# Placing each weight's rounding and rest by a time model of ScalarE and VectorE

### What does this kernel compute?

```python
u = rmsnorm(h, norm_mix_g)
qa, ka, va, qr, kr, vr, gr_out, g_a, g_r = split(u @ w_in)
# attention, 8 heads: two maps of 64 dims each, causal, ALiBi
a = softmax(s[0]) - lam * softmax(s[1]);  y_da = rmsnorm(a @ va) * g * (1 - lam_init)
# retention, 4 heads, qk 256, v 512, decay gamma ** distance
y_ret = head_rms((qr @ kr.T * decay) @ vr) * silu(gr_out)
h = h + (sigmoid(g_a) * (y_da @ w_proj_da) + sigmoid(g_r) * (y_ret @ w_proj_ret)) @ w_out
h = h + square(relu(rmsnorm(h, norm_mlp_g) @ w_up)) @ w_down
out = rmsnorm(h, final_norm_g)[16:]
```

### What was edited?

Each of the two engines gets a queue with a clock. `scalar_work` and `vector_work` list how long an engine's own work at a step takes and when it can begin; `Queue.put` walks through them and places a rounding (960 ns) or a rest (1150 ns) in a gap, or ahead of own work where the tile would be late. A rest may now stand at another step than its rounding everywhere, and may be put in another order. P is rounded during the key steps of heads 4 and 5, which stand in the plan within the turns of heads 2 and 3, and its high part moves to three cells of the ring of weights. Token tiles are loaded after other steps, and the places where they will land hold weights until then. What is computed stays the same.

```diff
-TOKENS_AFTER = {("gate", 2, 6): (0,), ("gate", 3, 3): (1,), ("gate", 3, 7): (2,),
-                **{("retV", d, 1): (d + 3,) for d in range(KT - 3)}}
+TOKENS_AFTER = {("gate", 3, 2): (0,), ("gate", 3, 7): (1,), **{("retV", d, 1): (d + 2,) for d in range(KT - 2)}}
+TOKENS_BEHIND = {**{d: ("K", DA_HEADS - 1, d // 2) for d in range(3)}, 3: ("T", DA_HEADS - 1), 4: ("retU", 0),
+                 **{d: ("retV", d - 5, 1) for d in range(5, KT)}}
 STREAM, FIRST_USE, LAST_USE = [], {}, {}
 
 
@@ -181,15 +182,86 @@
 
...
-TRANSFER_NS, LATENCY_NS = 1600, 2400
-TOKENS_NS = 12000
-SPLIT_NS, LOW_NS = 4500, 3000
-X_SLACK_NS = 5500
-early_ns = lambda tile: 12000 if tile[0] in ("gate", "retV") else 40000
-
-
-
-URGENT = ("S", "T")
+TRANSFER_NS, LATENCY_NS = 1620, 2100
+FIRST_TRANSFER_NS, TOKENS_NS = -8700, {("K", 0): 1, ("K", 1): 8}
+SCALAR_NS, VECTOR_NS, HAND_NS, OVER_NS = 960, 1150, 150, 300
+early_ns = lambda tile: {"gate": 14000, "retV": 14000, "x": 20000}.get(tile[0], 40000)
+
+
+def scalar_work(s):
+
+    kind = s[0]
...
+    if kind == "T":
+        return 0, 3400 if s[1] + 2 < DA_HEADS else 1250
+    return {"bcast": (0, 4700), "qrT": (0, 1100), "tT": (0, 1150), "qaT": (0, 2300), "S": (1550, 1350),
+            "retU": (0, 700), "yrT": (0, 600), "daU": (0, 700), "ydT": (0, 700), "mT": (0, 600), "uT": (0, 1250),
+            "fT": (0, 600)}.get(kind)
+
+
+def vector_work(s):
+
+    kind = s[0]
...
+    return {"stats": (0, 5900), "bcast": (1300, 1250), "qrT": (600, 1400), "tT": (600, 1400), "score": (0, 700),
+            "qaT": (1100, 2700), "T": (0, 1050), "retU": (700, 700), "yrT": (600, 650), "daU": (0, 700),
+            "ydT": (700, 700), "wd half": (0, 1350), "mT": (600, 650), "wo half": (0, 700), "uT": (350, 1100),
+            "fT": (600, 650)}.get(kind)
+
+
+P_FIRST = ("K", 4, 0)
+P_SPLIT_AT = {("K", 4, 1): [(0, 2)], ("K", 4, 3): [(2, 4)], ("K", 5, 1): [(4, LAST_BLOCK), (BLOCKS, 9)]}
+A_SPLIT_AT = {("retU", d + 1): js for d, js in enumerate(((0,), (1,), (2,), (3,), (4, 5), (6,), (8,)))}
+SCALAR_FIRST = {**dict.fromkeys(P_SPLIT_AT, 900), ("K", 5, 1): 1400, **dict.fromkeys(A_SPLIT_AT, 800),
+                ("T", DA_HEADS - 1): 1050, ("retU", 3): 4500, ("qr", 4): 1050, ("qa", 3): 200, ("qa", 4): 2150}
+VECTOR_FIRST = {**dict.fromkeys(P_SPLIT_AT, 1100), ("K", 5, 1): 1700, **dict.fromkeys(A_SPLIT_AT, 900),
+                ("T", DA_HEADS - 1): 1200, ("wr", 9): 5200, ("qr", 2): 2000, ("qa", 1): 3700, ("qa", 3): 1400,
+                ("qa", 5): 2500}
+
+
+class Queue:
+
+    def __init__(self, work, first, begin):
+        self.own = []
+        for i, s in enumerate(PLAN):
+            if s in first:
+                self.own.append((BEGIN[i], first[s], i))
+            if work(s):
+                after, ns = work(s)
+                self.own.append((BEGIN[i + 1] + after, ns, i))
+        self.now, self.last = begin, -1
+
+    def put(self, earliest, ns, latest, least, most):
+
+        while True:
+            release, own_ns, step = self.own[0] if self.own else (math.inf, 0, len(PLAN))
+            start = max(self.now, earliest)
+            waits = max(self.now, release) + own_ns
+            if step >= most or step >= least and (start + ns <= release + OVER_NS or waits > latest and start < waits):
+                break
+            self.now, self.last = waits, step
+            self.own.pop(0)
+        self.now = start + ns
+        under_way = int(np.searchsorted(BEGIN, start, side="right")) - 1
+        return start, max(min(under_way, step, most), self.last + 1, least)
 
 
 def place_tiles(cells):
@@ -198,9 +270,10 @@
     ends = [STEP[closes] if closes else len(PLAN) for _, _, closes, *_ in cells]
     used = [False] * len(cells)
     raw_cell, hi_cell, behind, hi_behind, first = {}, {}, {}, {}, {}
-    at, low_at = {}, {}
-    last, queue = 0, 0
-    ahead = lambda step, ns: int(np.searchsorted(BEGIN, BEGIN[step] - ns))
+    split_at, low_at = {}, {}
+    scalar, vector = Queue(scalar_work, SCALAR_FIRST, 12500), Queue(vector_work, VECTOR_FIRST, 20000)
+    freed_at = lambda n: BEGIN[free[n] + 1] if free[n] >= 0 else -20000
+    queue = FIRST_TRANSFER_NS
 
     def take(tile, n, freed):
 
@@ -208,41 +281,48 @@
+    due, most_of, later, most = {}, {}, math.inf, len(PLAN)
+    for tile in reversed(STREAM):
+        if not is_plain(tile):
+            step = STEP["retU", tile[1]] if tile[0] == "x" else FIRST_USE[tile]
+            later, most = min(BEGIN[step], later - VECTOR_NS), min(step, most)
+            due[tile], most_of[tile] = later, most
     for tile in STREAM:
         fits = [n for n in range(len(cells)) if tile in LAST_USE and LAST_USE[tile] < ends[n] and free[n] < FIRST_USE[tile]]
         if tile[0] == "x":
-
-            behind[tile] = STEP[("K", DA_HEADS - 1, tile[1] // 2)]
-            latest, needed = ahead(STEP["retU", tile[1]], SPLIT_NS), ahead(STEP["retU", tile[1]], LOW_NS)
+            behind[tile] = STEP[TOKENS_BEHIND[tile[1]]]
+            use = BEGIN[STEP["retU", tile[1]]]
         else:
             n = min(fits, key=lambda n: (free[n], ends[n], n))
             fits.remove(n)
             raw_cell[tile] = n
             take(tile, n, behind)
-            latest, needed = ahead(FIRST_USE[tile], SPLIT_NS), ahead(FIRST_USE[tile], LOW_NS)
-        begun = behind[tile]
-        queue = max(queue, BEGIN[begun + 1] if begun >= 0 else 0) + TRANSFER_NS
-        if tile == ("K", 1):
-            queue += TOKENS_NS
+            use = BEGIN[FIRST_USE[tile]]
+        queue = max(queue, BEGIN[behind[tile] + 1] if behind[tile] >= 0 else queue) + TRANSFER_NS
+        landed = queue + LATENCY_NS
+        queue += TOKENS_NS.get(tile, 0) * TRANSFER_NS
         if is_plain(tile):
             continue
-        landed = int(np.searchsorted(BEGIN, queue + LATENCY_NS + (X_SLACK_NS if tile[0] == "x" else 0)))
-        at[tile] = max(min(landed, latest), begun + 1)
+        wish = max(landed, use - early_ns(tile))
+        if tile in TOKENS_NS:
+            n = min(fits, key=lambda n: (free[n], n))
+            hi_cell[tile], split_at[tile], low_at[tile] = n, (0, landed), (0, landed)
+            take(tile, n, hi_behind)
+            continue
+        least, most = 0, most_of[tile]
         if tile[0] != "x":
-            at[tile] = max(at[tile], min(ahead(FIRST_USE[tile], early_ns(tile)), latest), last)
-        while PLAN[at[tile]][0] in URGENT and at[tile] < latest:
-            at[tile] += 1
-        if tile[0] != "x":
-            ready = [n for n in fits if free[n] < at[tile]]
-            n = max(ready, key=lambda n: (free[n], -ends[n], -n)) if ready else min(fits, key=lambda n: (free[n], n))
-            at[tile] = last = max(at[tile], free[n] + 1)
+            wish = max(wish, min(freed_at(n) for n in fits))
+            at_wish = [n for n in fits if freed_at(n) <= wish]
+            n = max(at_wish, key=lambda n: (free[n], -ends[n], -n))
             hi_cell[tile] = n
             take(tile, n, hi_behind)
-            assert at[tile] <= FIRST_USE[tile], tile
-        low_at[tile] = at[tile]
-        while (PLAN[low_at[tile]][0] in URGENT or PLAN[low_at[tile] - 1][0] == "T") and low_at[tile] < needed:
-            low_at[tile] += 1
-    return raw_cell, hi_cell, behind, hi_behind, first, at, low_at
+            least = hi_behind[tile] + 1
+        start, step = scalar.put(wish, SCALAR_NS, due[tile] - 3000, least, most)
+        split_at[tile] = step, start
+        start, step = vector.put(start + SCALAR_NS + HAND_NS, VECTOR_NS, due[tile] - 1400, step, most)
+        low_at[tile] = step, start
+        assert tile[0] == "x" or step <= FIRST_USE[tile], (tile, PLAN[step], start, use, split_at[tile], vector.last)
+    return raw_cell, hi_cell, behind, hi_behind, first, split_at, low_at
 
 
 SIGNALS = {
...
+        cells += [(ring + D * n, *span) for n in range(5, 8) for span in ((None, P_FIRST), (("retU", KT - 1), None))]
         cells += [(a_at + D * n, None, ("t", 3, 1)) for n in range(2)]
         cells += [(a_at + 4 * D, None, ("T", 0)), (a_at + 3 * D, ("t", 3, 1), ("T", 0))]
         cells += [(r_at, None, ("qr", KT - 1)), (r_at, ("qrT",), ("score", 0)), (r_at + D, None, ("t", 0, 1)),
...
-        cells += [(w_at + D * n, ("S", 6, 1), ("S", 7, 1)) for n in range(2)]
+        cells += [(w_at + D * n, ("S", 6 + n // 2, 1), ("yrT", 0)) for n in range(3)]
         cells += [(w_at + 4 * PITCH, ("S", 6, 1), ("retU", 0), "k_lo", DA_HEADS),
                   (hi_at, ("S", 6, 1), ("retU", 1), "k_lo", DA_HEADS),
                   (hi_at + DA_AT[2], ("T", 7), ("retV", 1, 0)), (hi_at + DA_AT[4], ("S", 7, 1), ("retV", 3, 0)),
                   (hi_at + DA_AT[8], ("S", 7, 1), ("retV", 5, 0))]
+        cells += [(x_at + (2 * d + n) * PITCH, ("K", DA_HEADS - 1, d // 2), PLAN[STEP[TOKENS_BEHIND[d]] + 1])
+                  for d in range(3, KT) for n in range(2)]
         cells += [(meta_at, ("retU", 0), None), (xo_at + D, ("T", 7), None), (xo_at, ("daU", KT - 1), None)]
```

(64 more changed lines are left out.)

### What did one profiled run look like?

How to read it: one execution, slowest core, us unless ns; L and a number is a source line. 1 busy time by engine, 2 the same in 40 slices (tenths; PEclk the granted TensorE clock), 3 DMA queues, 4 the chain that set the end, 5 groups by cost and what they waited for, 6 DMA issues and landing times.

```text
span 598.3 us, 7140 instructions; the slowest of 8 cores (592.8 to 598.3 us)
## 1 busy us (share of the span) xinstructions
PE 549.1 (92%) x2730; PEld 460.2 (77%) x2730; DVE 394.3 (66%) x521; ACT 321.0 (54%) x417; POOL 0.2 (0%) x4
## 2 busy tenths in 40 slices
PE   2997867998999999999779999999998989999994
PEld 1985646896689778977558888888887767888883
DVE  3988775036437657766789684722627988989893
ACT  4855577105243534463679875413416656867770
POOL 0000000000000000000000000000000000000000
PEclk9997889899599999999789999999999889999998
DMA  7998805005510221025596527384428999999930
GB/s 231 330 332 284 255 28 174 0 1 148 169 62 10 107 106 70 1 72 210 182 317 231 176 71 259 111 320 156 138 73 263 323 345 317 326 342 323 333 135 35
DMA packets 30386, 110.18 MB, mean 184 GB/s; under 512 B 3504, under 2 KB 3760, under 8 KB 30224
## 3 DMA queue, kind: packets, MB, share of 16 engines
q1 hardware_dynamic: 30352, 109.72, 55.1%
HBM read 109.19 MB, written 0.52 MB: 183 GB/s over the span
## 4 chain that ended last, share of the span: by engine, by line
PE 78%; DVE 12%; issue 4%; ACT 3%; DMA 2%; SPq 0%; DVEq 0%; ACTq 0%
PE psum L583 22%; PE psum L584 22%; PE psum L585 22%; DVE w_lo L571 4%; PE psum L699 3%; PE psum L698 3%; PE psum L801 2%; PE psum L607 2%; DMA xt_raw<-in_xt 2%; PE psum L705 1%; DVE ks L1202 1%; ACT w_hi L945 1%; PE psum L723 1%; DVE z L1283 1%; PE psum L719 0%
## 5 line engine op out<-in xcount | busy, mean ns | idle before, releaser
L571 DVE TENSOR_TENSOR w_lo<-w_raw,w_hi 128x1024 fp32r<-128x1024 f32 x176 | 209.1, 1221 | 49.0 <-ACT w_hi L945 46.5
L945 ACT ACTIVATE w_hi<-w_raw 128x1024 fp32r<-128x1024 f32 x176 | 179.9, 1054 | 86.4 <-PE psum L585 75.7
L583 PE MATMUL psum<-xt_hi,w_hi 128*128 128x348 f32 x192 | 63.4, 330 | 11.9 <-DVE xt_lo L1210 11.8
L584 PE MATMUL psum<-xt_lo,w_hi 128*128 128x348 f32 x192 | 62.5, 326 | 0.0
L585 PE MATMUL psum<-xt_hi,w_lo 128*128 128x348 f32 x192 | 62.4, 325 | 0.0
L583 PE MATMUL psum<-w_hi,xo_hi 128*128 128x512 f32 x96 | 44.3, 462 | 9.0 <-DVE w_lo L571 7.8
L583 PEld LDWEIGHTS psum<-xt_hi,w_hi 128*128 128x128 f32 x192 | 36.9, 192 | 13.3 <-issue 12.6
L1283 DVE CUSTOM_DVE_ANT_0 z<-psum,bias 128x1044 f32<-128x1044 f32 x16 | 19.9, 1245 | 35.2 <-PE psum L699 35.2
L584 PE MATMUL psum<-w_lo,xo_hi 128*128 128x512 f32 x96 | 41.9, 436 | 0.0
L585 PE MATMUL psum<-w_hi,xo_lo 128*128 128x512 f32 x96 | 41.6, 433 | 0.0
L1010 ACT ACTIVATE z<-z,few 128x1044 f32<-128x1044 f32 x16 | 18.7, 1168 | 38.2 <-DVE few L1288 38.2
(11 more groups left out here) (205 smaller groups left out, 1136.1 us busy)
## 6 DMA issues: line engine op xcount, KB each, us to landing
w_raw<-in_w SPq DMA_DIRECT2D x184, 512.0 KB, 11.0
xt_raw<-in_xt SPq DMA_DIRECT2D x8, 522.0 KB, 12.3
x_raw<-in_w SPq DMA_DIRECT2D x8, 512.0 KB, 6.4
decay<-in_decay SPq DMA_DIRECT2D x1, 1504.0 KB, 8.2
bias<-in_dist SPq DMA_DIRECT2D x1, 522.0 KB, 3.5
xo_raw<-in_xo SPq DMA_DIRECT2D x1, 512.0 KB, 17.6
x_res<-in_x_own SPq DMA_DIRECT2D x1, 512.0 KB, 15.1
g_fin<-in_g_fin SPq DMA_DIRECT2D x1, 512.0 KB, 5.9
```

The costliest lines, as they stand in the source:

```text
L571: return engine.tensor_tensor(lo[:, :], raw[:, 0:lo.shape[-1]], hi[:, :].bitcast(F32), ALU.subtract)
L583: nc.tensor.matmul(out, st_hi, mv_hi, start=first, stop=False)
L584: nc.tensor.matmul(out, st_hi, mv_lo, start=False, stop=False)
L945: return nc.scalar.activation(dst, src, func, scale=scale)
```

### How fast was the old version?

| | us |
|---|---|
| median of three runs | 599.09 (596.51 to 599.95) |
| profiled execution, its own time | 600.08 |
| span of its slowest core (core 1) | 598.3 |
| spans of the other cores | 592.8 to 595.5 |
| TensorE busy, of the span | 549.1 (92%) |
| VectorE busy | 394.3 (66%) |
| ScalarE busy | 321.0 (54%) |
| share of TensorE in the chain that ended last | 78% |
| mean granted clock of core 1, of the others | 0.953, 0.964 to 0.976 |

### What was predicted before the run?

TensorE was taken to bound the kernel, busy for 549.1 of 598.3 us. The sum 599.1 - 4 - 2 - 1 = 592.1 us, plus half a microsecond for worse placements, gave 592.6 us, range 587.5 to 599.5.

### Did it help?

New time over old: 1.018, so slower.

| | before | after |
|---|---|---|
| median, us | 599.52 (596.51 to 601.43) | 610.98 (607.56 to 611.83) |
| mean of the 8 cores' spans, over the runs | 594.1 | 602.0 |
| slowest core's span, over the runs | 597.2 | 608.6 |
| mean granted clock | 0.966 | 0.956 |

The kernel became slower, by a ratio of 1.018 (95% interval 1.0142 to 1.0217). The forecast was 592.6 us with a range up to 599.5. The slowest core lost 11.4 us, the mean core 7.9. Medians are of all executions, while the ratios, and the spans and clocks in this table (17 executions before, 4 after), leave out those that the chip ran in a slower state, which it sometimes enters whatever the kernel.

What follows compares the result with a forecast made beforehand.

Steps and rivals of the forecast that it cites:

- Roundings moved inside stretches where TensorE never waits bring nothing.: Wherever TensorE never waits in the old trace: moving roundings there was counted as no gain, with no term in the sum.
- One us back from the granted clock: Stretches 45 to 90 and 270 to 315 us: less idle time leaves the clock higher, 1 us of a 13 us shortfall.
- Four us from heads 6 and 7: Stretch 270 to 315 us: moving P's roundings and rests away removes about 4 of 6.2 us of TensorE's idle time.
- Two us from the start: Stretch 45 to 90 us, TensorE idle for 11.2 us: the queue model only reorders weights among remaining chains, 2 us gained.
- Heads 2 to 5 at no cost: P's work goes to the keys of heads 4 and 5, where TensorE hardly rests; no cost was counted.
- The other side: Fixed engine order: a rounding placed too early holds all behind it; three new 3.0 us waits, 604 us; slower 0.11.

### Why was the prediction wrong?

The main cause of the measured outcome: in the P times tokens stage the queue model put the rests of the weights behind work of VectorE that waits for the current step's end, and TensorE waited for them. In that stage, from `retU` 0 to `retU` 5 (its first five steps), the mean core took 42.2 us where it had taken 31.2. With eight of these rests put back ahead of that work and nothing else touched, the changed kernel took 599.60 us in place of 610.98; with eleven rests put late in the old kernel, that one took 616.77 in place of 599.66. The root is one number in the model: with work that an engine does at the start of a step booked one step earlier, the changed kernel took 597.95 us.

Point by point:

- **"Roundings moved inside stretches where TensorE never waits bring nothing."** This is the step that failed: it put at nothing a term that cost 11.0 us, as it looked only at waits that were there to be removed. The P times tokens stage had no wait for weights in the old trace because its rests were done four to eight steps ahead; the new places left none to two. VectorE's own work of the step before stood in front of them: it waits for ScalarE's 6.4 us of table loads, sigmoids and silu, and then for the end of TensorE's step. The trace of before showed the danger: VectorE idle for 5.74 us in this stage at no cost.
- **One us back from the granted clock**, as TensorE would idle less. It took more instead. In this stage no core had been below full clock before; after, TensorE's busy time for the same matmuls grew from 30.3 to 34.6 us on the mean core, and its idle time from 0.8 to 7.7. So about 4 of the 11.0 us are the clock, and 7 the waits themselves.
- **Four us from heads 6 and 7, by taking P's roundings and rests away from there.** The two waits for weights there, 5.3 us, did go, but not through P: with P rounded at head 7 again they stayed away, and the two heads took 37.8 us. The trace of before could have told, as both waits (core 1) were over before P's first rounding began at 309.3:

```profile
288.29 0.50 PE L583 MATMUL psum<-w_hi,xo_hi 128*128 128x512 f32 x1 [2.33 <-DVE w_lo L571]
...
308.90 0.50 PE L583 MATMUL psum<-w_hi,xo_hi 128*128 128x512 f32 x1 [2.99 <-DVE w_lo L571]
```

  The two heads took 38.1 us after 38.8, so 0.7 was won in place of 4. TensorE's idle time in them fell from 6.4 to 3.9 us on the mean core; what is left is, on core 4, 2.7 us for `z`, the softmax's numbers, and 2.1 ahead of head 7's scores, for which the profile names no releaser. Its busy time grew from 32.5 to 34.2 us, as the mean clock in the two heads fell from 0.91 to 0.84. With the booking changed they took 36.7 us.
- **Two us from the start**, by reordering weights. Right in size, and in kind: up to the retention scores the mean core took 90.0 us where it had taken 92.5, the projection of the queries giving most, and TensorE's waits for rests there fell from 7.7 to 5.2 us.
- **Heads 2 to 5 at no cost.** They took 81.5 us in place of 79.0. In heads 2 and 3 there is one new wait, 0.8 us ahead of head 3's scores, and 1.4 us more busy time at a lower clock on the mean core. P's work is not the reason, as the same stretch kept 80.8 us without it; it is the same booking, since with that alone changed the stretch took 79.4 and the wait was gone.
- **The other side.** The prediction named the mechanism (fixed order, work placed so that it holds all behind it, three new waits of 3.0 us, 604 us in all), but gave slower a chance of 0.11. Three new waits did come, 9.1 us together on core 4, 4.8 the longest; that their number and sum were so near is luck. The price lacked the lower clock behind them, and kept the 4 us of gain at heads 6 and 7 that did not come. The prediction also looked for work placed too early, where this was work placed one step too late.
- **Late stages**, of which the prediction says nothing. From the last step of A times tokens (`daV` 7) to the MLP 1.4 us were won: 5.7 through the projection of attention's output (`wd`), less 4.3 lost in the next one, `wo`, where VectorE waited 4.5 us for the core's own tokens (20.5 us from issue to landing on core 4, 15.1 on core 1 before). Whether the transfers queued ahead of them make this is open; no run tried it.

The parts that worked do not show in the time even when the fault is taken out. With the eight rests back the mean core's span was 590.3 us, 3.8 less than before, but the slowest core's 597.6, against 597.2. The cores' spans lay between 581.7 and 597.6 (means over the runs), before between 591.3 and 597.2, and the kernel's time is the slowest core's.

### What carries over to other kernels?

When a generator decides the order of work on an engine that runs in order, book each item by where it really stands in the instruction stream: "after the work done at the start of step i" is not "at step i + 1" if step i has more work behind a wait. Before pricing a reordering, look for idle time that costs nothing today because what is needed lies ahead of it; that is what a late placement turns into a wait. Before blaming a wait on some work, see that the work began before the wait ended. A just-in-time placement wins nothing where TensorE was never kept waiting, so there keep the slack. And with eight cores judge by the slowest: a gain of the mean core can be taken back by a wider spread.

### What did the runs show of the hardware?

VectorE keeps strictly to its order even if a later instruction is ready: in the changed kernel it lay idle for 6.75 us ahead of `a_lo`, up to 342.12 us, while both tiles of the next pair had been rounded by 328.35 and TensorE had been waiting for their rests since 340.2. The Trainium skill says so in the table at the head of "TensorE: Matmul & The Clock Gate", where ScalarE's and VectorE's queues are strict first in, first out. The trace agrees.

The clock can fall with such a wait and stay low when TensorE works again. On core 4 it fell at 342.5 us, within the wait of 4.83 us that ended at 345.02, to 0.50 (1.2 GHz), and stayed there up to 349.3; before and after it was full:

```profile
330.00:342.50 12.50, 7.34 (x40) 6.03 (x38) 4.72 (x6) 11.89 (x12) 0.00 (x0) 1.00 0.46 155
342.50:349.30 6.80, 4.28 (x10) 3.44 (x11) 6.51 (x7) 1.84 (x3) 0.00 (x0) 0.50 0.05 7
349.30:360.00 10.70, 9.32 (x49) 7.91 (x49) 5.36 (x6) 5.31 (x7) 0.00 (x0) 1.00 0.27 93
```

The Trainium skill's "TensorE: Matmul & The Clock Gate" tells of this in its section on HAM oscillation: idle gaps lower the clock, and the next work starts slow. The rows agree. But not every wait does it: the wait of 2.85 us that ended at 333.38 left core 4 at full clock, while on each of the other seven cores the same wait came with a fall to 0.50.

Not expected: cores that run the same instructions differ in it. In the kernel before every core waited for 1.9 us ahead of head 0's scores, up to 148.74 us on core 1 and 150.49 on core 2. Then core 1 was granted 0.78 from 150 to 180 us, with TensorE busy throughout, and core 2 full clock:

```profile
150.00:180.00 30.00, 30.00 (x124) 23.73 (x124) 12.35 (x21) 9.96 (x16) 0.00 (x0) 0.78 0.34 115
...
150.00:180.00 30.00, 29.51 (x142) 23.50 (x143) 15.90 (x26) 12.20 (x20) 0.00 (x0) 1.00 0.39 129
```

From the first scores of head 0 to those of head 1 the eight cores of that kernel took 22.7 to 28.4 us: 22.7 on the three that kept full clock, 28.4 on core 1, the slowest core of that execution. Nothing in these runs says what picks the core.
